# One fp32 encoder trunk on one core: a room for the first layer's second down weights, and a new load order in the first expert pairs

## The chip, the cores and the metric

One core of one Trainium2 chip runs the whole program. The metric is device time in microseconds, the median of three runs. Before the change it is 725.58 us (724.47 to 726.06). Engines: TensorE (PE; PEld are its weight loads), VectorE (DVE), ScalarE (ACT), GpSimd (POOL) and SyncE (SP), which in this kernel issues nearly all transfers.

## What is computed

Two layers over one sequence of 256 tokens with 1024 channels, in fp32. Layer 0 mixes tokens with sparse attention beside a gated spatial unit, layer 1 with trailing-window pooling. After each of them comes a mixture of experts: 32 experts of width 256, top-1 group and top-2 experts in it. The part of the reference that the change touches, cut:

```python
def hier_moe(h, w_gr, b_gr, w_er, b_er, w_gate, w_up, w_down):
    ...
        combine = jnp.sum(jax.nn.one_hot(expert_id, N_EXPERTS) * gate[..., None], axis=1)
        hg = jnp.einsum('sd,edf->sef', t, w_gate)     # w_gate (32, 1024, 256)
        hu = jnp.einsum('sd,edf->sef', t, w_up)       # w_up   (32, 1024, 256)
        act = jax.nn.silu(hg) * hu * combine[:, :, None]
        return jnp.einsum('sef,efd->sd', act, w_down) # w_down (32, 256, 1024)
```

All weights come from device memory: each expert has three matrices of 1 MB, so the expert part of a layer reads 96 MB (100.7 million bytes).

## The kernel before, in words

**The front.** SyncE's first loop (`for n in range(FIRST)`, L305 to L327) loads modulation, input and output weights in chunks of 2 MB, through the four slots of `ring`, through `dn_w` (as `scratch`), `early_w` and the arena. `early_w` is a tensor whose name is released at once; its memory is shared with later tensors. `xn` (two token tiles) holds the joined heads of the mixer (`catT`) until the output projection; `gates` has four vector rows, of which rows 2 and 3 hold two running sums that VectorE builds for layer 0 and that TensorE reduces inside the output projection (semaphore `reduced`). Neither `xn` nor rows 2 and 3 are used again until after layer 0's experts.

**The experts.** The 32 experts run in 16 pairs, two pairs to a group, the first two groups written out, the others in a loop on each engine (`Fori`), whose count is read from memory after routing (`grp_i`, set by `win_ready`; 8 groups here). Tokens are sorted by expert, so every pair works on 2 x 64 token places. For pair p, TensorE (`group`, in `experts`) does in this order: gate matmuls (L869), up matmuls (L881), the combining matmuls of pair p-2 (L916), the down matmuls of pair p-1 (L902), and the turning of pair p's activations (L889). VectorE and ScalarE make the activations and add the results between these steps.

**The buffers.** `ring` has four slots, one expert's gate and up weights in each; pairs alternate between two slots and the other two (b = 0, 1). `dn_w` holds the down weights of one pair and there is one such buffer. So gate p+2 may be loaded once gate p is multiplied (`gate_done`), up p+2 once up p is (`unit_done`), and down p once down p-1 is (`down_done`, two increments a pair). The last pair's down weights go into a ring slot (L385).

**SyncE's order** is that of its program, and it stops at each wait. In each layer: gate and up of pairs 0 and 1 and down of pair 0 (L330, L334, L338), then a wait for `win_ready`, then a loop over the groups from 1, in which for each pair p it loads gate p, up p, and then down p-1. After the last group of layer 0 it loads eight chunks of modulation weights and the pooling weights (L317, L399) for what lies between the two expert loops. TensorE waits for down weights with `dn_in[l]` at p x 16, one transfer counting 16.

Of the kernel before, what the change touches and what calls it, by code (L numbers as in the profile page):

```python
# [37 lines left out]
def trunk(nc, x, c, w_mod, b_mod, norm_mix, norm_ffn, w_in, kv_norm, w_kv_up, sgu_norm, w_s, b_s, w_o,  # L38
          w_pool, pool_scale, w_gr, b_gr, w_er, b_er, w_gate, w_up, w_down, norm_out, out):
    T, D = x.shape[1:]  # L40
    L, NE, _, FE = w_gate.shape
# [16 lines left out]
    with ExitStack() as ctx:  # L58
# [105 lines left out]
        def halves(vec):  # L164
# [3 lines left out]
        (m2a, m2b), (m4a, m4b), (m3a, m3b), (m5a, m5b) = halves((0, 2)), halves((0, 4)), halves((0, 3)), halves((0, 5))  # L168
        (n0a, n0b), (n1a, n1b) = halves((1, 0)), halves((1, 1))
        ATT, EARLY_W, ARENA_A, ARENA_B = CH, CH + 1, CH + 2, CH + 3  # L170
        front = [(("mod", 0), 0), (("mod", 1), 1), (("mod", 2), 2), (("mod", 3), 3), (("in", "kv"), ATT), (("in", "qi"), EARLY_W),
                 (m2a, 0), (m2b, 1), (n0a, 2), (("in", "q"), ATT), (("in", "v"), 3), (n0b, 0), (("in", "u"), 1),
                 (("out", 0), EARLY_W), (m4a, 2), (m4b, 0), (("out", 1), 3), (m3a, 2), (m3b, 1), (m5a, 0), (m5b, ATT),
# [96 lines left out]
            row_done row_kept pool_ready x_scaled out_dve out_stored scale_ready dve_own pool_own""".split()  # L270
        S = {n: sem(n) for n in names}
        chunk_in = [sem(f"chunk_in{i}") for i in range(CH + 4)]
        gate_in = [[sem(f"gate_in{l}_{i}") for i in range(2)] for l in range(L)]
        up_in = [[sem(f"up_in{l}_{i}") for i in range(2)] for l in range(L)]
        dn_in = [sem(f"dn_in{l}") for l in range(L)]
# [27 lines left out]
        @block.sync  # L303
        def _(sp):
            sp.dma_start(cs[:, 0, :], c.rearrange("b (p k) -> p (b k)", p=P)).then_inc(S["c_in"], 16)  # L305
            for t in range(TT):
                sp.dma_start(x_res[:, t, :], x[0, t * P:(t + 1) * P, :]).then_inc(S["x_in"], 16)
            win_in = w_in[0].rearrange("(p k) n -> p k n", k=KT)

            def chunk(n):  # L310

                kind, what = plan[n]
                dst, arrived = chunk_at(n), chunk_in[slot_of(n)]
                if kind == "mod":
                    l, v = mods[what // 2]
                    k = what % 2 * (KT // 2)
                    sp.dma_start(mod_at(n), w_mod[l].rearrange("(p k) n -> p k n", k=KT)[:, k:k + KT // 2, v * D:(v + 1) * D]  # L317
                                 ).then_inc(arrived, 16)
                elif kind == "out":
                    sp.dma_start(dst, w_o[0].rearrange("(k p) n -> p k n", p=P)[:, :, what * HALF:(what + 1) * HALF]  # L320
                                 ).then_inc(arrived, 16)
                elif what == "kv":
                    sp.dma_start(dst[:, :, 0:LAT], win_in[:, :, KV0:KV0 + LAT]).then_inc(arrived, 16)
                    sp.dma_start(dst[:, :, LAT:LAT + 72], win_in[:, :, KI0:KI0 + 72]).then_inc(arrived, 16)
                else:
                    a = {"qi": QI0, "q": Q0, "v": V0, "u": U0}[what]
                    sp.dma_start(dst, win_in[:, :, a:a + HALF]).then_inc(arrived, 16)  # L327

            def gate_load(l, b, e):
                sp.dma_start(of_pair(ring_w, l, b)[:, :, 0], w_gate[l][bass.ds(e, 2)].rearrange("o (p k) f -> p o (k f)", k=KT)  # L330
                             ).then_inc(gate_in[l][b], 16)

            def up_load(l, b, e):
                sp.dma_start(of_pair(ring_w, l, b)[:, :, 1], w_up[l][bass.ds(e, 2)].rearrange("o (p k) f -> p o (k f)", k=KT)  # L334
                             ).then_inc(up_in[l][b], 16)

            def down(l, e):
                sp.dma_start(dn_w[:, :].rearrange("p o t d -> p o (t d)"),  # L338
                             w_down[l][bass.ds(e, 2)].rearrange("o (p t) d -> p o (t d)", t=FT)).then_inc(dn_in[l], 16)

            for n in range(FIRST):
                slot_freed(sp, n)
                if slot_of(n) in (ARENA_A, ARENA_B) or plan[n] == m5b:
                    sp.wait_ge(S["p_turned"], 6)
                    sp.wait_ge(S["bT_ready"], 1)
                    sp.wait_ge(S["pv_done"], 4)
                chunk(n)

            def expert_at(j):
                return sp.value_load(eid_i[0:1, bass.ds(j, 1)], min_val=0, max_val=NE - 2)  # L350


            for l in range(L):
                if l == 0:
                    sp.wait_ge(S["dve_used"], by_dve.index(m3b) + 1)
                else:
                    sp.wait_ge(S["chunk_done"], chunk_no["mod", 19] + 1)
                gate_load(l, 0, 0)
                up_load(l, 0, 0)
                if l == 0:  # L360
                    sp.wait_ge(S["dve_used"], by_dve.index(m5a) + 1)
                    sp.wait_ge(S["chunk_done"], chunk_no["out", 1] + 1)
                else:
                    sp.wait_ge(S["chunk_done"], chunk_no["mod", 23] + 1)
                gate_load(l, 1, 2)
                up_load(l, 1, 2)
                if l == 0:
                    sp.wait_ge(S["dve_used"], by_dve.index(m5b) + 1)
                else:
                    sp.wait_ge(S["mix_done"], 10)  # L370
                down(l, 0)
                sp.wait_ge(S["win_ready"], l + 1)
                groups = sp.value_load(grp_i[0:1, l:l + 1], min_val=0, max_val=(PASSES - 1) * NE // XS) + NE // XS
                with sp.Fori(1, groups) as i:
                    for b in range(2):
                        e = expert_at(i * XS + 2 * b)
                        sp.wait_ge(E[l]["gate_done"], i * 2 + (b - 1))
                        gate_load(l, b, e)
                        sp.wait_ge(E[l]["unit_done"], i * 2 + (b - 1))
                        up_load(l, b, e)  # L380
                        e = expert_at(i * XS + (2 * b - 2))
                        sp.wait_ge(E[l]["down_done"], i * 4 + (2 * b - 2))
                        down(l, e)
                sp.wait_ge(E[l]["unit_done"], groups * 2 - 1)
                sp.dma_start(ring_d[:, pair_slots(l, 0)[1]], w_down[l][NE - 2:NE].rearrange("o (p t) d -> p o (t d)", t=FT)  # L385
                             ).then_inc(dn_last[l], 16)
                if l == 0:

                    for n in range(FIRST, len(plan)):
                        if n >= FIRST + CH:  # L390
                            slot_freed(sp, n)
                        elif slot_of(n) == pair_slots(l, 0)[1]:
                            sp.wait_ge(E[l]["down_done"], groups * 4)
                        else:
                            sp.wait_ge(E[l]["unit_done"], groups * 2 - (slot_of(n) == pair_slots(l, 0)[0]))
                        chunk(n)
                        if n == FIRST + CH - 2:
                            sp.wait_ge(E[l]["down_done"], groups * 4 - 2)
                            sp.dma_start(wpool, w_pool[0].rearrange("g (t p) n -> p g t n", p=P)).then_inc(S["wpool_in"], 16)  # L399
            for t in range(TT):  # L400
                sp.wait_ge(*((S["x_scaled"], 3), (S["out_dve"], 1))[t])
                sp.dma_start(out[0, t * P:(t + 1) * P, :], xn[:, t, :]).then_inc(S["out_stored"], 16)
            sp.wait_ge(S["out_stored"], 16 * TT)
# [83 lines left out]
        def _(pe):  # L487
# [364 lines left out]
            def experts(l):  # L852
# [39 lines left out]
                def down(p, w):  # L892

                    pe.wait_ge(e["actT_ready"], p + 1)
                    if not isinstance(p, int) or p >= 1:
                        pe.wait_ge(e["y_kept"], p * 2)
                    else:
                        pe.wait_ge(S["mod_kept"], (4, 8)[l])
                    for n in range(2):
                        for t in range(FT):  # L900
                            for h in range(2):
                                ins = pe.matmul(bank[n][h * WIN:(h + 1) * WIN, :], actT[:, t, h * WIN:(h + 1) * WIN],  # L902
                                                w[:, h, t, n * HALF:(n + 1) * HALF], start=(t == 0), stop=(t == FT - 1))
                        ins.then_inc(e["down_done"], 1)

                def combine(p, b, last=False):
# [17 lines left out]
                def group(i):  # L924
                    for b in range(2):
# [5 lines left out]
                            reduce((0, 5))  # L931
                        if n >= 2:
                            combine(p - 2, b)
                        if n >= 1:
                            pe.wait_ge(dn_in[l], p * 16)
                            down(p - 1, dn_w)
                        turn_act(p)

                pe.wait_ge(S["win_ready"], l + 1)
# [3 lines left out]
                with pe.Fori(2, groups) as i:  # L943
                    group(i)
                pe.wait_ge(dn_last[l], 16)
                down(groups * 2 - 1, ring_t[:, pair_slots(l, 0)[1]])
                combine(groups * 2 - 2, 0)
                combine(groups * 2 - 1, 1, last=True)

# [811 lines left out]
```

## Time and profile before

| | |
|---|---|
| median of three runs | 725.58 us (724.47 to 726.06) |
| profiled execution | 724.7 us, its span 722.6 us |
| mean granted TensorE clock | 0.984 of 2.4 GHz |
| TensorE busy | 642.3 us, 89% of the span |
| VectorE busy | 365.6 us, 51% |
| ScalarE busy | 173.2 us, 24% |
| bytes moved | 269.6 MB, mean 373 GB/s |
| layer 0's expert matmuls | from 183 to 418 us |
| layer 1's expert matmuls | from 478 to 712 us |

The page cuts the span in 40 slices of 18.07 us. Its digits are busy shares in tenths, its GB/s what the 16 transfer engines moved. A chain of waits is read backwards from the last instruction: each piece is what released the next one. A busy share of TensorE is an average over stages with different limits, so each stage is read by itself.

### The profile page before, as it was taken

Reading aid. Unit: us, or ns where it says so; the run is one execution under the profiler, and the core shown is the slowest. Engines: PE = TensorE matmul, PEld = TensorE weight load, DVE = VectorE, ACT = ScalarE, POOL = GpSimd, SP = SyncE. Lnnn points to the kernel's source line nnn. Section 1 sums busy time; section 2 is a strip of 40 time slices with the busy share of each in tenths; the row PEclk is TensorE's granted clock in tenths of the full one; section 3 lists DMA queues with packets and bytes.
Section 4 is the critical chain, followed back from the end, with each engine's and each line's share of the span. In section 5 each row is a group of like instructions: output and inputs, shape, how many; then the busy total and the mean of one; then the engine's idle time right before and its main releaser. Section 6 shows DMA issues by size and latency. Waiting matters only on the chain.

```text
span 722.6 us, 11521 instructions
## 1 busy us (share of the span) xinstructions
PE 642.3 (89%) x4266; PEld 387.3 (54%) x4266; DVE 365.6 (51%) x894; ACT 173.2 (24%) x368; POOL 24.9 (3%) x54
## 2 busy tenths in 40 slices
PE   2699999999998899898998899999889899889994
PEld 1487667467654454454544457575445554545542
DVE  1259876988354334433344388563443334433345
ACT  2113343032322111221112143232122111221123
POOL 5100400000000000000000000000000000000000
PEclk9999999998999999999999999799999999999998
DMA  8999973995579999999999999987999999999991
GB/s 334 353 405 392 335 294 136 411 421 221 233 290 422 420 422 421 422 423 421 422 422 422 416 397 409 362 339 302 422 421 421 422 422 421 423 423 422 421 382 58
DMA packets 49677, 269.61 MB, mean 373 GB/s; under 512 B 3796, under 2 KB 5908, under 8 KB 25072
## 3 DMA queue, kind: packets, MB, share of 16 engines
q1 hardware_dynamic: 48864, 268.22, 91.7%
q0 software_dynamic: 784, 1.00, 0.5%
q8 instruction: 19, 0.31, 0.2%
q14 instruction: 10, 0.08, 0.0%
HBM read 268.16 MB, written 1.05 MB: 373 GB/s over the span
## 4 chain that ended last, share of the span: by engine, by line
PE 49%; DMA 38%; DVE 5%; SPq 5%; issue 2%; ACT 1%; POOL 0%; POOLq 0%; ACTq 0%; DVEq 0%
DMA ring<-in_w_up 33%; PE bank L902 9%; PE bank L881 9%; PE bank L916 5%; PE bank L758 4%; PE bank L607 4%; DMA early_w<-in_w_in 3%; PE bank L869 2%; PE bank L832 2%; PE bank L682 2%; PE bank L692 2%; PE bank L533 2%; DMA dn_w<-in_w_down 2%; PE bank L647 1%; SPq L350 1%
## 5 line engine op out<-in xcount | busy, mean ns | idle before, releaser
L881 PE MATMUL bank<-ring,arena 128*64 128x256 f32 x1024 | 117.3, 382 | 28.4 <-DMA ring<-in_w_up 28.4
L869 PE MATMUL bank<-ring,arena 128*64 128x256 f32 x1024 | 117.6, 382 | 12.6 <-DMA ring<-in_w_gate 12.6
L1178 ACT CAST xn_parts<-arena 128x512 fp32r<-128x512 f32 x64 | 39.6, 618 | 304.9 <-DVE arena L1652 304.9
L881 PEld LDWEIGHTS bank<-ring,arena 128*64 128x64 f32 x1024 | 71.2, 137 | 73.4 <-DMA ring<-in_w_up 40.2
L902 PE MATMUL bank<-dn_w,hT 128*64 128x512 f32 x480 | 109.5, 598 | 0.8 <-DMA dn_w<-in_w_down 0.8
L869 PEld LDWEIGHTS bank<-ring,arena 128*64 128x64 f32 x1024 | 81.0, 137 | 41.6 <-issue 17.6
L1627 DVE SCALAR_TENSOR_TENSOR hT<-hT,bank 128x256 f32<-128x256 f32 x32 | 19.8, 618 | 119.9 <-PE bank L881 119.9
L916 PE MATMUL bank<-xn_parts,sel 128*128 128x512 f32 x256 | 67.1, 405 | 0.0
L902 PEld LDWEIGHTS bank<-dn_w,hT 128*64 128x64 f32 x480 | 32.0, 136 | 62.6 <-issue 60.7
L1652 DVE SCALAR_TENSOR_TENSOR arena<-bank,hT,gates 128x512 f32<-128x512 f32 x64 | 47.9, 749 | 23.9 <-PE bank L902 23.9
L916 PEld LDWEIGHTS bank<-xn_parts,sel 128*128 128x128 f32 x256 | 45.7, 188 | 21.0 <-issue 12.4
L1622 DVE SCALAR_TENSOR_TENSOR hT<-hT,bank 128x256 f32<-128x256 f32 x32 | 13.5, 421 | 83.8 <-ACT hT L1163 83.8
L1657 DVE TENSOR_TENSOR xn_parts<-arena,xn_parts 128x512 fp32r<-128x512 f32 x64 | 44.0, 687 | 2.8
L1156 ACT COPY arena<-arena 128x512 f32 x64 | 39.6, 623 | 5.2 <-issue 1.8
L533 PE MATMUL bank<-ring,cs 128*32 128x256 f32 x352 | 22.8, 404 | 18.0 <-DMA ring<-in_w_mod 18.0
L1310 DVE SCALAR_TENSOR_TENSOR gates<-ring,cs,gates 128x1024 f32<-128x1024 f32 x23 | 29.5, 1284 | 4.8 <-DMA ring<-in_w_mod 4.0
L533 PEld LDWEIGHTS bank<-ring,cs 128*32 128x32 f32 x352 | 11.0, 114 | 27.8 <-issue 15.1
L1634 DVE COPY hT<-arena 128x1 f32 (+1 forms) x32 | 4.9, 154 | 40.6 <-PE bank L916 40.6
L1163 ACT ACTIVATE hT<-bank 128x256 f32<-128x256 f32 x32 | 12.3, 383 | 46.4 <-PE bank L869 46.4
L889 PEld LDWEIGHTS bank<-ident,hT 128*128 128x128 f32 x64 | 6.5, 140 | 26.1 <-issue 24.9
L832 PE MATMUL bank<-sel,xn_parts 128*128 128x512 f32 x64 | 16.4, 415 | 0.2 <-DVE sel L1574 0.2
L1636 DVE SCALAR_TENSOR_TENSOR hT<-arena,hT 128x256 f32<-128x256 f32 x32 | 15.5, 485 | 1.2
(287 smaller groups left out, 683.7 us busy)
## 6 DMA issues: line engine op xcount, KB each, us to landing
ring<-in_w_gate SPq DMA_DIRECT2D x32, 2048.0 KB, 13.7
ring<-in_w_up SPq DMA_DIRECT2D x32, 2048.0 KB, 18.1
dn_w<-in_w_down SPq DMA_DIRECT2D x30, 2048.0 KB, 10.3
ring<-in_w_mod SPq DMA_DIRECT2D x21, 2048.0 KB, 18.5
ring<-in_w_in SPq DMA_DIRECT2D x2, 2048.0 KB, 22.7
arena<-in_w_mod SPq DMA_DIRECT2D x2, 2048.0 KB, 19.3
ring<-in_w_down SPq DMA_DIRECT2D x2, 2048.0 KB, 14.5
early_w<-in_w_in SPq DMA_DIRECT2D x1, 2048.0 KB, 21.1
```

Of the source, the lines that this page charges most:

```text
L533: ins = pe.matmul(quadrant(vec, q), cs[:, 2, k:k + 1].to_broadcast([P, 32]), by_quadrant(w[:, kk, :], q, natural), start=not last and kk = ...
L607: ins = pe.matmul(bank[banks[m // 2]][:, (m % 2) * T:(m % 2 + 1) * T], w[:, k, m * P:(m + 1) * P], hT[:, k, :], start=(k == 0), stop=(k == ...
L832: ins = pe.matmul(gather_bank(k)[:, :], turned(xn_parts[:, part], t, k, False), sel[:, t, :], start=(t == 0 and part == 0), stop=(t == TT ...
L869: ins = pe.matmul(bank[2][h * WIN:(h + 1) * WIN, 0:FE], xw[:, b, h, k, :], w[:, h, 0, k, :], start=(k == 0), stop=(k == KT - 1))
L881: ins = pe.matmul(bank[3][h * WIN:(h + 1) * WIN, 0:FE], xw[:, b, h, k, :], w[:, h, 1, k, :], start=(k == 0), stop=(k == KT - 1))
L902: ins = pe.matmul(bank[n][h * WIN:(h + 1) * WIN, :], actT[:, t, h * WIN:(h + 1) * WIN], w[:, h, t, n * HALF:(n + 1) * HALF], start=(t == 0 ...
L916: ins = pe.matmul(bank[4 + 2 * n + t][:, :], sel[:, b, t * P:(t + 1) * P], xn_parts[:, part, b, n * HALF:(n + 1) * HALF], start=(isinstanc ...
L1156: ins = act.copy(xw[:, b, h], xgT[:, :, bass.ds(start, WIN)])
L1178: act.copy(xn_parts[:, 0, b, at], y_s[:, b, at]).then_inc(e["y_hi"], 1)
L1310: ins = stt(acc, w, cs[:, 2, k:k + 1], acc, ALU.mult, ALU.add)
L1652: stt(y_s[:, b, at], bank[n][:, :], slot_gate[:, b:b + 1], gates[:, 2 * l + 1, at], ALU.mult, ALU.mult).then_inc(e["y_kept"], 1)
L1657: tt(xn_parts[:, 1, b, at], y_s[:, b, at], xn_parts[:, 0, b, at].bitcast(F32), ALU.subtract).then_inc(e["y_lo"], 1)
```

## The change

In layer 0 only, the down weights of pair 1 get a room of their own, `second_down`: the first expert's 1 MB in `xn`, the second's in rows 2 and 3 of `gates`. SyncE issues them as two transfers right behind the down weights of pair 0, after a wait on `reduced`, on the semaphore that `early_w` had. TensorE takes pair 1's down matmuls from there, and its counts of `dn_in` are one transfer lower for all later pairs of layer 0.

In both layers the first loop passes of SyncE are written out (pairs 2 to 7) in a new order, and the loop runs from group 4 with the down load ahead of the gate load. With g, u, d for gate, up and down and the pair's number:

- before, both layers: g2 u2 d1 g3 u3 d2 g4 u4 d3 g5 u5 d4 g6 u6 d5 g7 u7 d6 ...
- after, layer 0: g2 u2 g3 u3 d2 g4 u4 g5 u5 d3 g6 d4 u6 g7 d5 u7 d6 ...
- after, layer 1: g2 u2 g3 u3 d1 g4 d2 u4 g5 d3 u5 g6 d4 u6 g7 d5 u7 d6 ...

From d6 on both orders are the same. The number of transfers of pair weights, their bytes (but for one load in two halves) and all computing steps stay.

```diff
@@ -168,6 +168,7 @@
         (m2a, m2b), (m4a, m4b), (m3a, m3b), (m5a, m5b) = halves((0, 2)), halves((0, 4)), halves((0, 3)), halves((0, 5))
         (n0a, n0b), (n1a, n1b) = halves((1, 0)), halves((1, 1))
         ATT, EARLY_W, ARENA_A, ARENA_B = CH, CH + 1, CH + 2, CH + 3
+        second_down = (xn[:, :, :], gates[:, 2:4, :])
         front = [(("mod", 0), 0), (("mod", 1), 1), (("mod", 2), 2), (("mod", 3), 3), (("in", "kv"), ATT), (("in", "qi"), EARLY_W),
                  (m2a, 0), (m2b, 1), (n0a, 2), (("in", "q"), ATT), (("in", "v"), 3), (n0b, 0), (("in", "u"), 1),
                  (("out", 0), EARLY_W), (m4a, 2), (m4b, 0), (("out", 1), 3), (m3a, 2), (m3b, 1), (m5a, 0), (m5b, ATT),
@@ -270,6 +271,7 @@
             row_done row_kept pool_ready x_scaled out_dve out_stored scale_ready dve_own pool_own""".split()
         S = {n: sem(n) for n in names}
         chunk_in = [sem(f"chunk_in{i}") for i in range(CH + 4)]
+        second_in = chunk_in[EARLY_W]
         gate_in = [[sem(f"gate_in{l}_{i}") for i in range(2)] for l in range(L)]
         up_in = [[sem(f"up_in{l}_{i}") for i in range(2)] for l in range(L)]
         dn_in = [sem(f"dn_in{l}") for l in range(L)]
@@ -369,18 +371,46 @@
                 else:
                     sp.wait_ge(S["mix_done"], 10)
                 down(l, 0)
+                if l == 0:
+                    sp.wait_ge(S["reduced"], len(reduced))
+                    for half in range(2):
+                        sp.dma_start(second_down[half].rearrange("p t d -> p (t d)"),
+                                     w_down[l][2 + half].rearrange("(p t) d -> p (t d)", t=FT)).then_inc(second_in, 16)
                 sp.wait_ge(S["win_ready"], l + 1)
                 groups = sp.value_load(grp_i[0:1, l:l + 1], min_val=0, max_val=(PASSES - 1) * NE // XS) + NE // XS
-                with sp.Fori(1, groups) as i:
+                def gate_next(p, b, e):
+
+                    sp.wait_ge(E[l]["gate_done"], p - 1)
+                    gate_load(l, b, e)
+
+                def up_next(p, b, e):
+
+                    sp.wait_ge(E[l]["unit_done"], p - 1)
+                    up_load(l, b, e)
+
+                def down_next(p, e):
+
+                    sp.wait_ge(E[l]["down_done"], p * 2)
+                    down(l, e)
+
+                gate_next(2, 0, 4), up_next(2, 0, 4), gate_next(3, 1, 6), up_next(3, 1, 6)
+                if l == 0:
+                    sp.wait_ge(E[l]["down_done"], 2)
+                    down(l, 4)
+                    gate_next(4, 0, 8), up_next(4, 0, 8), gate_next(5, 1, 10), up_next(5, 1, 10), down_next(3, 6)
+                else:
+                    down_next(1, 2)
+                    gate_next(4, 0, 8), down_next(2, 4), up_next(4, 0, 8), gate_next(5, 1, 10), down_next(3, 6), up_next(5, 1, 10)
+                gate_next(6, 0, 12), down_next(4, 8), up_next(6, 0, 12), gate_next(7, 1, 14), down_next(5, 10), up_next(7, 1, 14)
+                with sp.Fori(4, groups) as i:
                     for b in range(2):
+                        e = expert_at(i * XS + (2 * b - 4))
+                        down_next(i * 2 + (b - 2), e)
                         e = expert_at(i * XS + 2 * b)
-                        sp.wait_ge(E[l]["gate_done"], i * 2 + (b - 1))
-                        gate_load(l, b, e)
-                        sp.wait_ge(E[l]["unit_done"], i * 2 + (b - 1))
-                        up_load(l, b, e)
-                        e = expert_at(i * XS + (2 * b - 2))
-                        sp.wait_ge(E[l]["down_done"], i * 4 + (2 * b - 2))
-                        down(l, e)
+                        gate_next(i * 2 + b, b, e)
+                        up_next(i * 2 + b, b, e)
+                sp.wait_ge(E[l]["down_done"], groups * 4 - 4)
+                down(l, NE - 4)
                 sp.wait_ge(E[l]["unit_done"], groups * 2 - 1)
                 sp.dma_start(ring_d[:, pair_slots(l, 0)[1]], w_down[l][NE - 2:NE].rearrange("o (p t) d -> p o (t d)", t=FT)
                              ).then_inc(dn_last[l], 16)
@@ -900,7 +930,7 @@
                         for t in range(FT):
                             for h in range(2):
                                 ins = pe.matmul(bank[n][h * WIN:(h + 1) * WIN, :], actT[:, t, h * WIN:(h + 1) * WIN],
-                                                w[:, h, t, n * HALF:(n + 1) * HALF], start=(t == 0), stop=(t == FT - 1))
+                                                w[h][:, t, n * HALF:(n + 1) * HALF], start=(t == 0), stop=(t == FT - 1))
                         ins.then_inc(e["down_done"], 1)
 
                 def combine(p, b, last=False):
@@ -931,9 +961,12 @@
                             reduce((0, 5))
                         if n >= 2:
                             combine(p - 2, b)
-                        if n >= 1:
-                            pe.wait_ge(dn_in[l], p * 16)
-                            down(p - 1, dn_w)
+                        if l == 0 and n == 2 and isinstance(i, int):
+                            pe.wait_ge(second_in, arrivals(place["out", 0]) + 32)
+                            down(1, second_down)
+                        elif n >= 1:
+                            pe.wait_ge(dn_in[l], p * 16 if l == 1 or n == 1 else p * 16 - 16)
+                            down(p - 1, (dn_w[:, 0], dn_w[:, 1]))
                         turn_act(p)
 
                 pe.wait_ge(S["win_ready"], l + 1)
@@ -943,7 +976,8 @@
                 with pe.Fori(2, groups) as i:
                     group(i)
                 pe.wait_ge(dn_last[l], 16)
-                down(groups * 2 - 1, ring_t[:, pair_slots(l, 0)[1]])
+                last = ring_t[:, pair_slots(l, 0)[1]]
+                down(groups * 2 - 1, (last[:, 0], last[:, 1]))
                 combine(groups * 2 - 2, 0)
                 combine(groups * 2 - 1, 1, last=True)
```

## Rows read from the trace of the kernel before

**Rows 1.** The page's 40 slices of 18.07 us: transfer engines.
```profile
DMA  8999973995579999999999999987999999999991
GB/s 334 353 405 392 335 294 136 411 421 221 233 290 422 420 422 421 422 423 421 422 422 422 416 397 409 362 339 302 422 421 421 422 422 421 423 423 422 421 382 58
```

**Rows 2.** The page's chain that ended last, by line.
```profile
DMA ring<-in_w_up 33%; PE bank L902 9%; PE bank L881 9%; PE bank L916 5%; PE bank L758 4%; PE bank L607 4%; DMA early_w<-in_w_in 3%; PE bank L869 2%; PE bank L832 2%; PE bank L682 2%; PE bank L692 2%; PE bank L533 2%; DMA dn_w<-in_w_down 2%; PE bank L647 1%; SPq L350 1%
```

**Rows 3.** Windows: stretch, length, busy per engine (instructions), clock, DMA share, GB/s.
```profile
206.00:400.00 194.00, 173.76 (x1176) 97.58 (x1172) 77.80 (x174) 40.80 (x79) 0.00 (x0) 1.00 1.01 422
...
450.00:460.90 10.90, 10.22 (x55) 6.67 (x58) 5.35 (x31) 1.11 (x4) 0.00 (x0) 0.53 1.02 422
```

**Rows 4.** Timeline of SyncE, layer 0: start and length in us, transfer issued.
```profile
161.77 0.37 SPq L338 DMA_DIRECT2D dn_w<-in_w_down  x1
186.62 0.41 SPq L330 DMA_DIRECT2D ring<-in_w_gate  x1
189.92 0.38 SPq L334 DMA_DIRECT2D ring<-in_w_up  x1
202.69 0.38 SPq L338 DMA_DIRECT2D dn_w<-in_w_down  x1
```

**Rows 5.** The chain in order of time, layer 0: start, length in us, what.
```profile
192.01 3.60 PE bank L869 x32
195.61 3.45 PE bank L881 x32
199.07 3.43 PE bank L902 x16
202.87 3.60 PE bank L869 x32
206.47 3.45 PE bank L881 x32
209.93 2.04 PE bank L916 x8
211.97 3.61 PE bank L902 x16
215.76 10.97 DMA dn_w<-in_w_down
...
400.68 3.67 PE bank L881 x32
```

**Rows 6.** Issues at 186.6 and 189.9: KB, us from issue to landing.
```profile
ring<-in_w_gate SPq DMA_DIRECT2D x1, 2048.0 KB, 7.5
...
ring<-in_w_up SPq DMA_DIRECT2D x1, 2048.0 KB, 9.1
```

**Rows 7.** The chain in order of time, layer 1.
```profile
486.40 3.60 PE bank L869 x32
490.00 3.45 PE bank L881 x32
493.46 3.46 PE bank L902 x16
...
498.79 17.30 DMA ring<-in_w_up
...
695.03 3.67 PE bank L881 x32
```

**Rows 8.** Timeline of SyncE, layer 1: the second down load.
```profile
497.09 0.38 SPq L338 DMA_DIRECT2D dn_w<-in_w_down  x1
```

**Rows 9.** Transfers from 494 to 500 us: code packet's share, down load's landing.
```profile
q8 instruction: 1, 0.02, 1.6%
issues: line engine op xcount, KB each, median us to landing
dn_w<-in_w_down SPq DMA_DIRECT2D x1, 2048.0 KB, 9.1
```

**Rows 10.** Transfers from 260 to 400 us, by queue.
```profile
q1 hardware_dynamic: 7661, 59.08, 101.3%
```

## The prediction, made before the changed kernel ran

> **What bounds the kernel now.** I read the page's slices first. The transfer engines are full (422 GB/s) in most of the span and thin in three places: around 110 us, in slices 10 to 12 (163 to 217 us, 221 to 290 GB/s) and in slices 27 to 29 (470 to 524 us, 302 to 362 GB/s) [rows 1]. The last two are the starts of the two expert loops. The page's chain then says that a third of the span hangs on the arrival of up weights [rows 2]. From 206 to 400 us the windows view shows the DMA share at 1.01 and TensorE 173.8 us busy of 194: the transfers are the bound there, TensorE has about a tenth in hand [rows 3]. One load of two experts is 2.097 MB, at 422 GB/s 4.97 us. A pair needs three of them, gate, up and down: 14.91 us. In the chain of layer 0 TensorE needs for one pair that waits for nothing 3.60 (gate) + 3.46 (up) + 2.04 (combine) + 3.6 (down) and about 0.3 for the turn: 13.05 us [rows 5].
>
> So what counts is when the transfer stream gets going at each loop's start. I number pairs 0 to 15 and write g3, u3, d3 for the gate, up and down load of pair 3. In layer 0 SyncE issues d0 at 161.77, g2 at 186.62, and d1 only at 202.69, because d1 goes into the one down buffer and waits for the down matmuls of pair 0, which end at 199.07 + 3.43 = 202.50 [rows 4, 5]. g3 and u3 stand behind that wait, though their buffers came free at 195.6 and 199.1, the ends of pair 1's gate and up [rows 5]. u2 landed 9.1 us after its issue at 189.9, at 199.0 [rows 6]; then the queue was dry until 202.7. Layer 1 repeats it: pair 1's gate ended at 490.00 and d1 was issued at 497.09 [rows 7, 8].
>
> **Two prices of a load.** Issued into a dry queue it landed after 7.5 us (g2) [rows 6]; with work queued ahead it landed 4.97 us behind the one before it (u2 did, 199.0 against 194.1). So a landing is the later of "issue + 7.5" and "previous landing + 4.97". Two loads were late by this rule: d2 of layer 0 took 11.0 us from 215.76 to 226.7, where u3's landing at 220.2 (d1 202.69 + 7.5 + two loads) would make it 225.2, so about 1.6 late [rows 4 to 6]; and d1 of layer 1 took 9.1 instead of 7.5, again 1.6 late, while a code packet took 1.6% of 16 engines over 6 us, 1.5 us of one engine [rows 9]. I read both as one engine held up by a code packet. [...]
>
> **Part 1: the extra room.** Layer 0's d1 becomes two halves of 1 MB behind d0 in the queue, at about 162.2. The wait added ahead of them (`reduced`) is for two small reductions inside the output projection, which lies before d0's issue; I take it as 0, and behind it SyncE has only the wait for routing. They land about 5 us after d0, near 179, and g2 isn't issued until 186.6: nothing is behind them. The cover is this idle stretch; without it they would cost 4.97 us. TensorE's down of pair 1 has the same 16 matmuls with other operands; cost 0, by the equal forms 3.43 to 3.61 [rows 5]. This takes one load, 4.97 us, out of the full stream.
>
> **Part 2: the order in layer 0**, now g2 u2 g3 u3 d2 g4 u4 g5 u5 d3 g6 d4 u6 g7 d5 u7, then d6 g8 u8 and so on, as before. Walked with the rule: u2 lands 199.0; g3 (issued 195.7) 204.0; u3 (199.1) 208.9; d2 (202.7) 213.9; g4 (206.6) 218.9; u4 (210.0) 223.9. TensorE runs pairs 2 and 3 without a wait, gate 4 starts at 215.9 + 13.05 = 228.9. g5 (219.6) 228.8; u5 (223.0) 233.8; d3 waits for pair 2's down, 228.7, and lands 238.8; g6 243.7. TensorE is ready for d3 at 228.9 + 9.1 = 238.0, so down 3 ends at 242.5 and d4 is issued at 242.6: landing 250.1 instead of 248.7, 1.4 us dry. u6 255.1, g7 260.0, d5 265.0, u7 270.0. Down 5 ends at 268.7, d6 lands 276.3, 1.3 us dry. g8 281.3, u8 286.2. From here the stream gains 1.86 us of backlog a pair on TensorE (14.91 against 13.05) and doesn't run dry. u15 lands 7 pairs later, 390.6, against the 400.68 at which its matmuls start now [rows 5]. **10.1 us.** What waited behind d1 is late next as d3 and d5, by little.
>
> **Part 3: the order in layer 1**, in the old clock, with no extra room: g2 u2 g3 u3 d1 g4 d2 u4 g5 d3 u5 and so on. u2 lands 494.3; g3 499.3; u3 504.3; d1, issued 497.0 as now [rows 8], 509.3. TensorE comes to it at 497.3 + 9.1 = 506.4, so this edit adds a TensorE wait of 2.9 us; queued behind are the turn and pair 3. Down 1 ends 512.9; g4 514.2; d2 lands 513.0 + 7.5 = 520.5 (1.3 dry). u4 525.5, then g5 d3 u5 g6 d4 u6 g7 d5 u7 without a gap to 570.2; down 5 ends 568.9, d6 lands 576.5 (1.3 dry), u8 586.4. Now u3 lands 498.79 + 17.30 = 516.1 [rows 7], so u8 at 516.1 + 5 x 14.91 = 590.6. **4.3 us.** The rest of layer 1, u15 at 695.03 included [rows 7], moves with it.
>
> **The code packets.** The old numbers hold one lag of 1.6 us in each layer and my walk holds none. Code must still be loaded. Bounds: 0, if it again falls into a dry spell, and 3.2 a layer, if the packet that fell into a gap near 200 us now meets the same engine in a full queue. I take 1.6 a layer, the value of both rows that show it. Gain: 10.1 - 1.6 + 4.3 - 1.6 = 11.2 us.
>
> **Between the loops** nothing changes in order: slices 23 to 26 stay near 400 GB/s [rows 1] while TensorE, VectorE and ScalarE do the pooling layer, and the loads there wait for the same matmuls, so it all moves earlier together. Only the clock may not: from 450 to 461 us TensorE was granted 0.53 of its clock (1.2 of 2.4 GHz) [rows 3]. How long the low stretch is after a shift I can't tell; a third of it more or less, 3.5 us, is 1.7 us of TensorE's path either way.
>
> **Sum.** The profiled execution took 724.7 us (span 722.6): 724.7 - 11.2 = 713.5. The median of the three runs is 0.9 above the profiled one, so **714.4**.
>
> **The rivals.**
> A. *The code packets cost nothing.* 14.4 us gained: 711.2, with a shorter low-clock stretch 709.5. For it: code packets before 206 us fell into gaps. Against: both loads that were late in the trace were late at a loop's start.
> B. *The queue stays short of work in layer 1.* The edit there adds no room; each down is issued only when the one before it is used, and if the 1.3 us dry spell returns at every pair from d2 to d6, 5 x 1.3 = 6.5 instead of 2.6 are lost: layer 1 gains nothing, 718.3. Against: the walk has several loads queued behind every down.
> C. *It doesn't do what it says*: g3 is held by something else, or what is won is waited for in between the loops. 725.6. Against: gate 1 ends 7 us before d1's issue [rows 5, 7].
> D. *Slower.* SyncE's new loop lies differently in its code, and every pass loads code through the full queue: 1.6 us for each pass, four passes a layer and two layers, 12.8 us, and each issue behind it is held: 714.4 + 12.8 = 727.2, 728 with the issues held. It decides from seven passes on (7 x 1.6 = 11.2). From 260 to 400 us the present loop moved no code, only the data queue has a line there [rows 10]. The Trainium skill ("Runtime: NRT & Kernel Launch", Instruction fetch mechanics) says that a taken branch whose target isn't in the sequencer's two pages forces a fetch before execution goes on; the trace shows no such fetch in the present loop.
>
> **How the numbers follow.** Forecast (712.5 to 716.5) 0.52; A 0.18; B (716.5 to 720) 0.15; C 0.06; D 0.05; 0.02 better than all of them and 0.02 between B and C. The range 709.5 to 718.5 takes the forecast, A, and most of B with two packet lags. This kernel can be told from no change at about 0.2%, 1.5 us: faster 0.52 + 0.18 + 0.15 + 0.04 = 0.89, same 0.06, slower 0.05.
>
> **What the new profile would show.** Two loads of 1 MB issued near 162; g3 issued near 195.7 and u3 near 199.1; DMA at 422 GB/s from about 189 on, with dips of about 1.4 us near 245 and 271; last up matmuls of layer 0 near 391 to 392; in layer 1, g3 issued at the end of pair 1's gate matmuls, ahead of d1, and one wait of about 3 us for d1 in the down of pair 1; code packets in the loops' starts only. I'm wrong if the first pairs run slower than 13.05 us without a DMA wait, if d2 to d6 are late again and again, or if code packets appear inside the loops.

## The result and the profile after

The changed kernel takes 720.20 us (five runs, 718.63 to 721.01); before it is 725.58 (723.09 to 727.45 in five runs). The ratio is 0.9937, interval 0.9907 to 0.9966: 5.4 us won, where 11.2 were forecast, and outside the stated range. Eight later runs of the same kernel (the last experiment below) have a median of 718.34 us beside 724.9 for the kernel before, just inside the range's end of 718.5; the median of all thirteen is 718.8. So in device time the gain is 5 to 7 us, and what a stage won or lost is read from the profiles. The profiled execution took 721.0 us, its span is 717.6, 5.0 under that of before.

The page's two lines of the transfer engines, answering [rows 1]:

```profile
DMA  8999973998599899999999999989799899999991
GB/s 333 352 405 393 341 279 137 411 422 370 223 422 418 319 425 382 422 422 422 422 423 421 413 399 411 377 351 423 295 423 422 354 426 421 423 422 422 421 407 58
```

Slice 10 (161 to 179 us) went from 221 to 370, slices 11 and 12 from 233 and 290 to 223 and 422. But slices 14 and 16 (319, 382), 29 and 32 (295, 354) have new holes, where the old kernel was at 420 to 422.

I cut each profile in four by two kinds of marks: the issue of g2 in each layer, and the start of pair 15's up matmuls. For before these are 186.62 and 400.68 in layer 0 and 481.93 and 695.03 in layer 1. All times in us:

| kernel | layer 0: g2 to u15 | between | layer 1: g2 to u15 | after u15 |
|---|---|---|---|---|
| before | 214.1 | 81.2 | 213.1 | 27.5 |
| changed | 208.0 | 81.2 | 214.6 | 27.5 |
| forecast for changed | 205.6 | 81.2 | 210.4 | 27.5 |

So layer 0 won 6.1 us of the 8.5 forecast, and layer 1 lost 1.5 where 2.7 were to be won. The front, up to g2, is 0.4 shorter.

SyncE's issues in layer 0, changed kernel (start, length in us), answering [rows 4]:

```profile
162.29 0.47 SPq L377 DMA_DIRECT2D xn<-in_w_down  x1
162.80 0.43 SPq L377 DMA_DIRECT2D gates<-in_w_down  x1
...
195.41 0.37 SPq L332 DMA_DIRECT2D ring<-in_w_gate  x1
198.86 0.37 SPq L336 DMA_DIRECT2D ring<-in_w_up  x1
202.29 0.37 SPq L340 DMA_DIRECT2D dn_w<-in_w_down  x1
...
228.39 0.37 SPq L340 DMA_DIRECT2D dn_w<-in_w_down  x1
232.37 0.37 SPq L332 DMA_DIRECT2D ring<-in_w_gate  x1
245.41 0.37 SPq L340 DMA_DIRECT2D dn_w<-in_w_down  x1
```

g3, u3, d2 and d3 are issued within 0.4 us of the walk. d4 is issued at 245.4, not at 242.6. TensorE's timeline in layer 0 and then in layer 1 shows why; "idle" in brackets is what it waited before a group:

```profile
235.71 2.11 PE L946 MATMUL bank<-xn_parts,sel 128*128 128x512 f32 x8
240.02 5.35 PE L932 MATMUL bank<-dn_w,hT 128*64 128x512 f32 x16 [2.21 <-DMA dn_w<-in_w_down]
...
497.89 2.11 PE L946 MATMUL bank<-xn_parts,sel 128*128 128x512 f32 x8
503.96 6.55 PE L932 MATMUL bank<-dn_w,hT 128*64 128x512 f32 x16 [3.97 <-DMA dn_w<-in_w_down]
```

The same 16 matmuls took 3.43 to 3.61 us in the chain of before [rows 5, 7], and 3.65 as its timeline counts them:

```profile
226.78 3.65 PE L902 MATMUL bank<-dn_w,hT 128*64 128x512 f32 x16 [0.84 <-DMA dn_w<-in_w_down]
```

Here they take 5.35 and 6.55. The windows view (stretch, length, busy time of PE, PEld, DVE, ACT, POOL, granted clock, DMA share, GB/s) of the same places:

```profile
237.00:240.00 3.00, 0.81 (x4) 0.35 (x2) 1.96 (x6) 0.00 (x0) 0.00 (x0) 1.00 0.99 412
240.00:243.40 3.40, 3.38 (x10) 0.99 (x12) 0.17 (x2) 0.00 (x0) 0.00 (x0) 0.53 0.85 345
243.40:246.00 2.60, 2.60 (x16) 0.98 (x14) 1.33 (x2) 0.62 (x1) 0.00 (x0) 0.96 0.04 16
...
499.00:504.00 5.00, 1.03 (x7) 0.52 (x5) 2.13 (x7) 0.00 (x0) 0.00 (x0) 0.90 1.01 423
504.00:509.00 5.00, 5.00 (x12) 1.45 (x14) 0.75 (x1) 0.45 (x1) 0.00 (x0) 0.50 0.60 249
509.00:512.00 3.00, 3.00 (x20) 1.27 (x18) 1.35 (x2) 0.82 (x3) 0.00 (x0) 0.86 0.18 25
```

TensorE idles for a down load, its granted clock falls to about half, 1.2 of 2.4 GHz, and the work it does next is the down matmuls whose end releases the next down load. That load is issued late, and the transfer engines nearly stand still: 16 GB/s after 243.4 us, 25 GB/s after 509 us.

In layer 1 the issue of d2 moved to 510.56, 6.6 us after d1's matmuls could start, and it landed 7.6 us later:

```profile
490.57 0.37 SPq L340 DMA_DIRECT2D dn_w<-in_w_down  x1
494.54 0.37 SPq L332 DMA_DIRECT2D ring<-in_w_gate  x1
510.56 0.37 SPq L340 DMA_DIRECT2D dn_w<-in_w_down  x1
...
dn_w<-in_w_down SPq DMA_DIRECT2D x1, 2048.0 KB, 7.6
```

### The profile page after: what moved, and what is told of

It reads as the page before. It is cut to its first block, busy times and chain, and to the rows that moved or that the text cites. A ratio compares the mean times of both kernels' runs of the same rounds, so it can differ in the third digit from the quotient of the medians.

```text
span 717.6 us, 11380 instructions
## 1 busy us (share of the span) xinstructions
PE 643.9 (90%) x4266; PEld 384.1 (54%) x4266; DVE 366.0 (51%) x894; ACT 173.1 (24%) x368; POOL 25.0 (3%) x54
## 4 chain that ended last, share of the span: by engine, by line
PE 53%; DMA 35%; DVE 5%; SPq 4%; issue 1%; ACT 1%; POOL 0%; POOLq 0%; ACTq 0%; DVEq 0%
DMA ring<-in_w_up 21%; PE bank L932 12%; DMA dn_w<-in_w_down 9%; PE bank L911 9%; PE bank L899 5%; PE bank L946 4%; PE bank L788 4%; PE bank L637 4%; DMA early_w<-in_w_in 3%; DMA ring<-in_w_mod 2%; PE bank L862 2%; PE bank L712 2%; PE bank L722 2%; PE bank L563 2%; PE bank L677 1%
## 5 line engine op out<-in xcount | busy, mean ns | idle before, releaser
L932 PE MATMUL bank<-dn_w,hT 128*64 128x512 f32 x464 | 110.5, 620 | 11.2 <-DMA dn_w<-in_w_down 11.2
L911 PEld LDWEIGHTS bank<-ring,arena 128*64 128x64 f32 x1024 | 72.1, 137 | 59.3 <-DMA ring<-in_w_up 24.7
L899 PEld LDWEIGHTS bank<-ring,arena 128*64 128x64 f32 x1024 | 76.7, 137 | 39.0 <-issue 12.0
L862 PEld LDWEIGHTS bank<-sel,xn_parts 128*128 128x128 f32 x64 | 15.8, 330 | 0.8 <-issue 0.8
```

The source lines that it names most:

```text
L862: ins = pe.matmul(gather_bank(k)[:, :], turned(xn_parts[:, part], t, k, False), sel[:, t, :], start=(t == 0 and part == 0), stop=(t == TT ...
L899: ins = pe.matmul(bank[2][h * WIN:(h + 1) * WIN, 0:FE], xw[:, b, h, k, :], w[:, h, 0, k, :], start=(k == 0), stop=(k == KT - 1))
L911: ins = pe.matmul(bank[3][h * WIN:(h + 1) * WIN, 0:FE], xw[:, b, h, k, :], w[:, h, 1, k, :], start=(k == 0), stop=(k == KT - 1))
```

## The experiments

My theory after the result had three parts. The gain is layer 0's alone. In layer 1 the new order makes TensorE wait, the wait costs the clock, and the clock costs the next load. What remains is won by a load order in which no down load comes late. The rivals: both layers contribute; the low clock stands beside the real cause, a transfer queue that is late anyway; the room, or the order, is nothing without the other. In the diffs `gate_next(4, 0, 8)` stands for g4, `up_next(4, 0, 8)` for u4 and `down_next(2, 4)` for d2, each with its own wait ahead of it; where the room exists, d2 is the first load into `dn_w` behind d0. The diffs are cut and in part put together.

**Layer 0's part alone** (layer 1 in its old order, written out for pairs 2 to 7):

```diff
                 if l == 0:
                     ...
                 else:
-                    down_next(1, 2)
-                    gate_next(4, 0, 8), down_next(2, 4), up_next(4, 0, 8), ...
+                    gate_next(2, 0, 4), up_next(2, 0, 4), down_next(1, 2)
+                    gate_next(3, 1, 6), up_next(3, 1, 6), down_next(2, 4)
+                    ...
```

> Layer 0 as changed (extra room and its order), layer 1 in the order of before. My theory, from the two traces (layer 0's u15 came 6.2 us earlier counted from pair 0's gate, layer 1 took 1.5 us longer from its first gate load to u15): the change's gain is all layer 0's and the new order in layer 1 costs. Expected 719.2 us (725.6 - 6.4), about 1 us under the changed kernel's 720.2, with layer 1 taking 213.1 us again from g2's issue to u15's matmuls. The rival, that layer 1's order brings part of the gain and layer 0's the rest, expects 721.5 or more.

Measured: 718.29 us, ratio 0.9902 (0.9877 to 0.9926). Layer 1 took 213.2 us from g2 to u15. Leaving half of the change out is no worse than the whole of it (720.20 and later 718.34) and by the profiles 1.4 us better in layer 1: the new order there doesn't pay. Layer 0 took 206.5 us, 1.5 less than in the changed kernel, with the very same instructions. The difference is in the wait for d3:

```profile
241.42 3.65 PE L937 MATMUL bank<-dn_w,hT 128*64 128x512 f32 x16 [2.52 <-DMA dn_w<-in_w_down]
...
238.00:241.00 3.00, 0.89 (x4) 0.39 (x3) 1.88 (x6) 0.00 (x0) 0.00 (x0) 1.00 1.04 431
241.00:245.00 4.00, 3.58 (x16) 1.10 (x17) 1.00 (x3) 0.62 (x1) 0.00 (x0) 1.00 0.73 295
```

This execution idled even longer, 2.52 us, and kept its clock. So a wait of this length sometimes costs the clock and sometimes not: it did in the changed kernel's two profiles (the second is below) and in the warm-wait kernel's, where this part of layer 0 is the same, and not here. Where it did, layer 0 took 208.0, 208.3 and 208.1 us.

**Layer 1's part alone** (no room; layer 0 in the old order):

```diff
-                if l == 0:
-                    sp.wait_ge(S["reduced"], len(reduced))
-                    for half in range(2):
-                        sp.dma_start(second_down[half]...)
...
-                        if l == 0 and n == 2 and isinstance(i, int):
-                            pe.wait_ge(second_in, arrivals(place["out", 0]) + 32)
-                            down(1, second_down)
-                        elif n >= 1:
-                            pe.wait_ge(dn_in[l], p * 16 if l == 1 or n == 1 else p * 16 - 16)
+                        if n >= 1:
+                            pe.wait_ge(dn_in[l], p * 16)
```

> Layer 0 as before (no room, old order, written out for pairs 2 to 7), layer 1 in the changed order. My theory: 727 us (725.6 + 1.5), because TensorE idles about 4 us for d1 in the down of pair 1, its granted clock falls to 1.2 GHz, those 16 matmuls take over 6 us instead of 3.5, and d2's issue is late by it. The rival, my walk of the prediction (2.7 to 4.3 us won in layer 1), expects 721.3 to 722.9.

Measured: 726.53 us, ratio 1.0011 (0.9986 to 1.0036), so no change that can be measured. By the profile layer 1 took 214.5 us, 1.4 more than before; TensorE idled 3.96 us for d1 and its down matmuls took 6.17 us:

```profile
509.24 6.17 PE L932 MATMUL bank<-dn_w,hT 128*64 128x512 f32 x16 [3.96 <-DMA dn_w<-in_w_down]
```

The forecast's 2.7 to 4.3 us of gain aren't there. A loss of 1.4 is in the profile but not shown by the times.

**A warm wait.** Four matmuls whose results nobody uses, in the place of the wait for d1 in layer 1:

```diff
+                def filler(p, count):
+                    pe.wait_ge(e["actT_ready"], p + 1)
+                    pe.wait_ge(e["y_kept"], p * 2)
+                    for _ in range(count):
+                        pe.matmul(bank[0][:, :], ident[:], rows[:, 0:HALF], start=True, stop=True)
...
                         elif n >= 1:
+                            if l == 1 and n == 2:
+                                filler(1, 4)
                             pe.wait_ge(dn_in[l], p * 16 if l == 1 or n == 1 else p * 16 - 16)
```

> The changed kernel, with four extra fp32 matmuls (128x128 by 128x512, about 0.95 us each, results unused) on TensorE in layer 1 between pair 1's activations and the wait for its down weights. My theory, that the idle wait costs the clock and the clock costs the next load: granted clock stays at 2.4 GHz there, the 16 down matmuls take 3.6 instead of 6.55 us, d2 is issued and lands 3 us earlier, all of layer 1 behind it follows: 717.2 us. The rival, that the low clock is only beside the point and d2 is bound by the transfers, expects 720.2 us with d2's landing unchanged.

Measured: 718.23 us, ratio 0.9894 (0.9867 to 0.9921). TensorE's timeline and the clock (the first line is the filler; the timeline counts its four matmuls as eight):

```profile
501.05 3.59 PE L946 MATMUL bank<-rows,ident 128*128 128x512 f32 x8
505.24 3.65 PE L937 MATMUL bank<-dn_w,hT 128*64 128x512 f32 x16 [0.60 <-DMA dn_w<-in_w_down]
...
502.00:505.00 3.00, 2.64 (x7) 0.85 (x5) 1.41 (x5) 0.00 (x0) 0.00 (x0) 1.00 1.00 418
505.00:509.00 4.00, 3.76 (x18) 1.24 (x18) 0.81 (x2) 0.62 (x1) 0.00 (x0) 1.00 0.80 332
```

The clock stays, the down matmuls take 3.65 us instead of 6.55, and layer 1 takes 212.1 us instead of 214.6: 2.6 us from work that does nothing (3.0 expected). d2 is issued 32.3 us after g2 and not 35.2. The rival falls for this stage: the low clock caused the delay. The 2.6 us are one profile's against another's; the device time doesn't show them, since this kernel's median is 2.0 us under the changed kernel's first one and level with its later one, 718.34.

**The down load ahead of the up load.** Only neighbours change places in the queue:

```diff
 layer 0:  g2 u2 g3 u3 d2 g4 u4 g5 ...
-          u5 d3
+          d3 u5
 layer 1:  g2 u2 g3 ...
-          u3 d1
+          d1 u3
```

> The changed kernel with two neighbours in the queue swapped: in layer 0 d3 goes ahead of u5, in layer 1 d1 goes ahead of u3. Walked with the landing rule: in layer 0 d3 lands at 235.9 before TensorE needs it at 237.8, u15 comes 2.8 us earlier; in layer 1 d1 lands about 504.5 (old clock) before 506.4, TensorE doesn't wait, its clock stays up, no dry spell before d2: 5.3 us. Expected 712.1 us. The rival, that a later up load makes TensorE wait as long for the ups, expects 718 to 720.

Measured: 714.17 us, ratio 0.986 (0.9821 to 0.9899); 712.6 to 717.6 in four runs. Layer 1 took 210.5 us, 4.1 less than in the changed kernel (5.3 expected), layer 0 207.1, 0.9 less (2.8 expected); there u3 and u5 landed 6.1 and 5.9 us behind the load before them, not 4.97, and what held them isn't shown. TensorE comes to d3 without a wait and waits 0.1 us for d1:

```profile
237.88 3.65 PE L937 MATMUL bank<-dn_w,hT 128*64 128x512 f32 x16
...
495.97 3.65 PE L937 MATMUL bank<-dn_w,hT 128*64 128x512 f32 x16
```

The other part of the gain in this kernel's profile isn't the edit's: between the loops it took 77.8 us instead of 81.2. The granted clock in the changed kernel and then in this one, from the pooling layer into routing:

```profile
430.00:444.80 14.80, 14.80 (x168) 11.11 (x167) 12.29 (x25) 7.04 (x16) 0.69 (x1) 1.00 1.03 409
444.80:455.00 10.20, 9.53 (x52) 5.25 (x55) 5.75 (x36) 0.90 (x3) 0.00 (x0) 0.51 1.02 420
...
445.00:448.40 3.40, 2.73 (x15) 1.15 (x18) 2.10 (x13) 0.69 (x2) 0.00 (x0) 0.65 1.03 419
448.40:460.00 11.60, 10.99 (x82) 6.33 (x83) 9.30 (x40) 3.14 (x6) 0.00 (x0) 0.96 1.02 422
```

The low stretch there was some 10 us long in the one and some 3.5 in the other.

**The room with the old order.** Layer 0: g2 u2 g3 u3 d2 g4 u4 d3 g5 u5 d4 ...; layer 1 as before:

```diff
                 if l == 0:
-                    ... gate_next(5, 1, 10), up_next(5, 1, 10), down_next(3, 6), gate_next(6, 0, 12), down_next(4, 8), ...
+                    ... down_next(3, 6), gate_next(5, 1, 10), up_next(5, 1, 10), down_next(4, 8), gate_next(6, 0, 12), ...
```

> Layer 0 with the extra room alone and the old order behind it (g2 u2 g3 u3 d2 g4 u4 d3 g5 u5 d4 ...), layer 1 as before. My theory: the room does nearly all of layer 0's work and the new order there little, since with the old order the queue is dry once, before d3 (down 2 ends near 228.5, u4 has landed near 225), some 6 us, against three short dry spells with the new one: 208.5 us from g2's issue to u15's landing in layer 0 (the changed kernel 207.9, e1 206.4), 213.1 in layer 1, in all 719.7 us. The rival, that the order is what counts, expects 723 or more.

Measured: 720.47 us, ratio 0.9954 (0.9929 to 0.9979). Layer 0 took 209.9 us (208.5 expected). Of the 6.1 us that layer 0 won, the room with the old order brings 4.1 and the new order behind it 2.0 (3.4 in layer 0 of the first experiment, where the clock stayed), by one profile each. The queue was dry once, before d3, as expected:

```profile
226.00:231.00 5.00, 5.00 (x32) 2.00 (x30) 4.15 (x10) 1.45 (x3) 0.00 (x0) 1.00 0.17 26
```

**A room in both layers**, with layer 0's order of the swapped kernel in both:

```diff
-        second_down = (xn[:, :, :], gates[:, 2:4, :])
+        second_downs = ((xn[:, :, :], gates[:, 2:4, :]), (xn[:, :, :], gates[:, 1:3, :]))
...
                 if l == 0:
                     sp.wait_ge(S["reduced"], len(reduced))
-                    ...
+                else:
+                    sp.wait_ge(S["x_ready"], TT * 3)
+                for half in range(2):
+                    sp.dma_start(second_downs[l][half]...)
```

> As e4, and layer 1 has a room too (its pair 1's down weights in the token buffer and vector rows 1 and 2, loaded behind d0); both layers run layer 0's order of e4. Expected: in layer 1 the stream doesn't stop between d0 and g2 (2.3 us won), g2 comes later but before its use, and 2 us less are taken in all than in e4: 712.0 us. The rival, that the extra load only delays g2 and brings nothing, expects 714 to 716.

Measured: 712.15 us, ratio 0.9831 (0.9791 to 0.987), the lowest median of all; the ratio's interval overlaps the swapped kernel's. Layer 1 took 206.2 us, 4.3 less than in the swapped kernel; the stretch between the loops was the long one again, 81.2, so its profiled execution doesn't show the whole of it. Between d0 and g2 the transfers no longer stop (changed kernel first, then this one):

```profile
474.00:480.00 6.00, 5.22 (x50) 3.16 (x46) 2.11 (x5) 1.11 (x3) 0.00 (x0) 1.00 0.60 214
...
474.00:480.00 6.00, 5.22 (x49) 3.22 (x45) 1.77 (x5) 1.45 (x3) 0.00 (x0) 1.00 1.02 422
```

**The order without a room**: both layers run g2 u2 g3 d1 u3 g4 d2 u4 g5 d3 u5 ... The edits are those of layer 1's part alone and of the swap.

> No extra room; both layers run layer 1's order of e4 (g2 u2 g3 d1 u3 g4 d2 u4 g5 d3 u5 ...). It prices the room: layer 0 should take what layer 1 took in e4, 210.5 us from g2's issue to u15's landing, against 207.1 there: 714.2 + 3.5 = 717.7 us. The rival, that in the right order the room brings nothing, expects 714; that the order is nothing without the room, 722.

Measured: 720.15 us, ratio 0.9939 (0.9917 to 0.9961). Layer 0 took 212.0 us (210.5 expected): 2.1 under before, 4.9 above the swapped kernel, which has the room and the order that goes with it. One load of the full stream is 4.97. So an order with the down load in time, without any extra memory, gets about what the whole change gets: 720.15 us against 720.20 and 718.34, with overlapping intervals of the ratio.

**The changed kernel again**, run beside the last three:

> The changed kernel again, beside the others of this call. Expected 720.2 us; in the pooling layer between the loops a low-clock stretch of 3.4 to 10.2 us, and the time from layer 0's u15 to layer 1's g2 longer by half of it (77.9 us in e4 with 3.4 us, 79.6 in e2 with 6.8, 81.3 in the changed kernel with 10.2).

Measured: 718.34 us, ratio 0.9914 (0.9888 to 0.9939), 716.3 to 722.2 in eight runs. Its profile has 208.3, 81.2 and 214.4 us, within 0.3 of the first, with the clock low after the waits for d3 and d1 and for some 10 us between the loops.

The stages of all of them, from their profiles:

| kernel | median | layer 0 | between | low clock between | layer 1 |
|---|---|---|---|---|---|
| before | 725.6 | 214.1 | 81.2 | 10.2 | 213.1 |
| changed | 720.2 | 208.0 | 81.2 | 10.2 | 214.6 |
| e1, layer 0 alone | 718.3 | 206.5 | 81.3 | 10.2 | 213.2 |
| e2, layer 1 alone | 726.5 | 214.0 | 79.5 | 6.8 | 214.5 |
| e3, warm wait | 718.2 | 208.1 | 81.2 | 10.2 | 212.1 |
| e4, down before up | 714.2 | 207.1 | 77.8 | 3.4 | 210.5 |
| e5, room, old order | 720.5 | 209.9 | 79.5 | 6.8 | 213.0 |
| e6, rooms in both | 712.2 | 207.3 | 81.2 | 10.2 | 206.2 |
| e7, order, no room | 720.2 | 212.0 | 81.2 | 10.2 | 210.8 |
| e8, changed again | 718.3 | 208.3 | 81.2 | 10.2 | 214.4 |

## Why the prediction was wrong

The direction was right: the kernel is faster, by about half of what was forecast.

**What bounds the kernel**: right. All that was won or lost is transfer time at the two loops' starts, and u15 of either layer follows it. From 280 to 388 us the changed kernel ran at 422 GB/s as before [rows 3].

**Part 1, the room**: right. The two halves went at 162.3 and 162.8 under the idle stretch, g2 wasn't delayed, and the load taken out of the full stream, priced at 4.97 us, is worth the 4.9 by which the stages with and without it differ (212.0 against 207.1).

**Part 2, layer 0's order**: the walk is right in its mechanism, 205.6 us with one packet lag against 208.0 measured. The term missing is the clock. I had TensorE ready for d3 at 238.0 and d3 landing at 238.8, wrote the wait down as a delay of TensorE with slack to cover it, and gave down 3 its old 3.6 us. Its lag of 1.6 us I added to the sum only; put into the walk, ahead of d3, it makes the wait 2.4 us. The wait was 2.2 us, the clock fell, down 3 took 5.35 and d4 was issued 2.8 us after the walk. The clock's part is about 1.5 of the missing 2.4 (208.0 against the first experiment's 206.5, same instructions, clock kept). Most of the rest is the dry spell before d6, 2.0 instead of 1.3 us, because a load into a queue that has just run dry took 7.6 to 7.9 us and not 7.5.

**Part 3, layer 1's order**: this step failed. The prediction says "this edit adds a TensorE wait of 2.9 us; queued behind are the turn and pair 3", and then "Down 1 ends 512.9", 3.6 us after d1's landing. I priced what stands behind the wait and not what the wait does to the next work. It was 4.0 us long, the 16 matmuls after it took 6.55, and d2 was issued 6.6 instead of 3.7 us after d1's landing. The warm wait shows 2.6 us of the 4.2 missing as the clock's. The rest is again landings. In the warm kernel d2 was issued at 508.94, 1.3 us before g4 landed, with the transfer engines already down at 85 GB/s; it took 8.9 us, 1.4 more than the 7.5 of the walk, and the spell before d6 was 1.8 us. I can't tell from these runs what holds such a load for another 1.4 us; a code packet is one candidate, and no run took it away.

**The code packets**: a lag came in each layer, with another size. u3 of layer 0 landed 0.8 us late (g3 and u4 0.3 and 0.2 more), u3 of layer 1 1.1 us and u4 0.9. That code packets caused these isn't shown. The changed kernel moved none from 280 to 388 us and none from 540 to 690, so rival D didn't come.

**Rival B**, "the queue stays short of work in layer 1", named the right stage and the wrong cause: it had the dry spell return at every pair. It came twice, 4.3 us before d2 and 1.9 before d6, and the first was so long because of the clock. That its 718.3 us is near the measured times is luck.

**Between the loops** I had said that the clock might not shift with the rest, 1.7 us either way. In the two profiles it didn't matter, 81.2 in both.

**The range**: 709.5 to 718.5 was built from lags of packets and one stretch of clock, with each as an error of its own. It held no case in which a wait that the change itself adds lowers the clock of the work that feeds the queue. The prediction had the low stretch between the loops before it [rows 3] and used it only there. The page that fits is the Trainium skill's "TensorE: Matmul & The Clock Gate", Part 1 (The HAM clock gate): the clock follows how busy the array has lately been. The traces agree in direction: the granted clock was 1.00 and 0.90 in the stretches with the two waits and 0.53 and 0.50 right behind them. By that page the cost is slower matmuls for a while; in the expert loops here it reached the end only where the slow matmuls released a load that the queue was short of.

## What to carry to other kernels

When an edit makes TensorE wait, price the work right behind the wait at half clock too, and ask which transfer its end releases: here 4 us of waiting cost 3 us more in the matmuls and left the transfer queue dry for 4.3 us where 1.3 were expected. In a single queue, order loads by when they are needed and by what can be issued without a wait; in layer 1 moving one down load ahead of one up load was worth 4.1 us, nearly as much as the 4.9 us that a room of 2 MB was in layer 0. And a filler of useless matmuls is a cheap test of whether a clock is a cause.

## What the runs showed of the hardware beyond that

The length of a wait alone doesn't tell whether the clock falls behind it. Over the starts of the expert loops in all ten profiles, the waits for a down load of 1.4 to 1.9 us (some twenty) weren't followed by a low clock: the 16 matmuls took 3.65 us. Of the seven of 1.97 to 2.54 us, five were (1.97, 2.21, 2.32, 2.38 and 2.54 us, with 5.07 to 5.35 us for the matmuls) and two weren't (2.13 and 2.52). The three of 4.0 to 4.1 us all were, with 6.2 to 6.6 us. The shortest that cost it, in the warm-wait kernel's layer 1, and the longer one of the swapped kernel that didn't:

```profile
547.92 5.35 PE L937 MATMUL bank<-dn_w,hT 128*64 128x512 f32 x16 [1.97 <-DMA dn_w<-in_w_down]
...
511.22 3.65 PE L937 MATMUL bank<-dn_w,hT 128*64 128x512 f32 x16 [2.13 <-DMA dn_w<-in_w_down]
```

The first of them moved nothing: the down load that its matmuls released was issued at 553.30 and landed 5.0 us behind the one before it, for the queue had work. The same low clock cost time where the queue was short and none where it wasn't.

Between the loops the clock was low for 3.4, 6.8 or 10.2 us in different profiles, and the stage took 77.8, 79.5 or 81.2 us: so the time grows by half of the low time. The changed kernel's eight later runs spread over 5.8 us. I take this stage for a part of that spread; the runs have times only, so it isn't shown.
